# A two-layer hybrid decoder on eight cores: the order of every engine's work from a model of the program instead of from written offsets

## What was changed

The guessed waits (`waits_on`), the bank times (`bank_uses`), `schedule` and all offsets go away. The program is emitted once with a log: every step (the code between two yields) records which semaphore events it needs, which it makes, which PSUM banks it takes, and on TensorE the time of its matmuls at full clock. `order_of` then runs all engines in a model with written durations and one queue for all transfers. Among the steps that are ready on an engine, TensorE takes the one least advanced in its stream (`at`), ScalarE the one that was ready first, with 1.3 us added where its function table would have to be loaded, and the others the one ready first. The program is emitted again in that order. TensorE's units are cut into smaller steps, so a stream can be left between the gate and the up projection of one unit. The third stream's place in the rank is fixed to 7.25 to 8.75 stages. The instructions, the buffers and what waits on what remain.

```diff
-    def schedule(due): ...            # units of both streams, costs, E[u]
-ORDER, E = plan()
+S_FROM, S_TO = 7.25, 8.75
+LASTS = {"act_kd": 0.33, "act_state_cast": 0.53, ..., "pool_kdm": 0.9, ...}
+LASTS_OF = {"act": 0.6, "dve": 0.7, "pool": 1.3}
+TABLE_LOAD = 1.3
+MOVES = {"dma_wcast": 3.2, "dma_wcopy": 1.6, "dma_wscr": 1.6, "dma_xb": 1.7, "dma_x": 0.8, "dma_state": 0.8, ...}
+LANDS = 2.0
+def order_of(steps, used):
...
+    while queue:
+        now, eng = min(queue)
...
+        for p in heads[eng]:
+            ready = can(eng, p, now)
+            if ready is None:
+                continue
+            st = steps[eng][p][done[eng][p]]
+            rank = st.at if eng == "tensor" else ready
+            if eng == "scalar":
+                need = [TABLE[ev[0]] for ev in st.makes if ev[0] in TABLE]
+                rank += TABLE_LOAD if need and need[0] != table else 0.0
+            if best is None or (rank, p) < best[:2]:
+                best = (rank, p, st)
...
+        end = now + (st.work if eng == "tensor" else 0.0)
...
+            elif kind == "dma":
+                end += 0.55 if eng == "gpsimd" else 0.06
+                dma_free = max(dma_free, end + 0.6) + MOVES.get(stem if stem in MOVES else stem[:-1], 0.3)
+                t = dma_free + LANDS
+            elif kind == "pe":
+                t = end + 0.17
+            else:
+                end += lasts(ev[0])
+                t = end + 0.15
...
-def interleave(parts):                # the lowest yielded time first
+def interleave(eng, parts, log, order):
+    if order:
+        for g in parts:
+            next(g)
+        for p in order[eng]:
+            next(parts[p], None)
+        return
...
@@ IN (tensor)
                     else:
                         group((c, s, "g", j), g[:, :], ...)
+                        yield
+                        u = take(e, own[(2 * j + 1) % 3], (c, s, "u", j))
                         group((c, s, "u", j), u[:, :], ...)
@@ ffn (scalar), as in all activities
-                        yield E[(c, s, "IN", j)] + 0.25
+                        yield
                         e.wait_ge(*filled((c, s, "g", j)))
@@ tensor
-                for u in ORDER:
+                interleave("tensor", [units_of(thread_queue(0)), units_of(thread_queue(1)), units_of(sample_queue())], log, order)
@@ build_program
+    log = Log()
+    _, tabs = emit({}, None, log)
+    order, _ = order_of(log.steps, {...})
     for _ in range(2):
-        nc, old = emit(old)
+        nc, old = emit(old, order, Log())
```

More of the change, by code:

```diff
@@ L1 @@
 import math
+from collections import Counter
 from contextlib import ExitStack
@@ L268, in state_units @@
     return out
[L271 to L330, removed]
@@ L333, in bank_uses @@
[L333 to L364, removed]
@@ L387, in thread_queue @@
         for u, cost in us:
-            out.append((u, cost, k + cum / total + lead))
+            out.append((u, k + cum / total + lead))
             cum += cost
     return out
[L393 to L440, removed]
@@ L443, in plan, with sample_queue, __init__ @@
[L443 to L448, removed]
-ORDER, E = plan()
+S_FROM, S_TO = 7.25, 8.75
+def sample_queue():
+    us = state_units()
+    return [(u, S_FROM + (S_TO - S_FROM) * n / len(us)) for n, (u, _) in enumerate(us)]
+class Step:
+    def __init__(self, at):
+        self.at, self.needs, self.makes, self.banks, self.work = at, [], [], [], 0.0
@@ new lines, with lasts @@
+LASTS_OF = {"act": 0.6, "dve": 0.7, "pool": 1.3}
+TABLE = {"act_silu": "silu", "act_siluS": "silu", "act_gate": "silu", "act_gelu": "gelu", "act_exp": "exp", "act_expS": "exp",
+         "act_sqrt": "sqrt", "act_sqrtS": "sqrt", "act_init": "exp"}
+TABLE_LOAD = 1.3
+MOVES = {"dma_wcast": 3.2, "dma_wcopy": 1.6, "dma_wscr": 1.6, "dma_xb": 1.7, "dma_x": 0.8, "dma_state": 0.8, "dma_retp": 0.8,
+         "dma_rot": 3.2, "dma_masks": 0.6}
+LANDS = 2.0
+def lasts(name):
+    return LASTS.get(name, LASTS_OF[name.split("_")[0]])
@@ new lines, in order_of, with push, arm, can @@
+def order_of(steps, used):
+    left, when = Counter(), {}
+    for parts in steps.values():
+        for part in parts:
+            for st in part:
+                left.update(st.makes)
+    waiting, heads, order = {}, {}, {eng: [] for eng in steps}
+    done = {eng: [0] * len(parts) for eng, parts in steps.items()}
+    free, holds, queue, n = {eng: 0.0 for eng in steps}, {}, [], 0
+    dma_free, table = 0.0, None
+    def push(t, eng):
+        queue.append((t, eng))
+    def arm(eng, p, t):
+        parts = steps[eng][p]
+        k = done[eng][p]
+        if k == len(parts):
+            heads[eng].pop(p, None)
+            return
+        st = parts[k]
+        unmet, ready = 0, max(t, st.at if eng != "tensor" else 0.0)
+        for ev in st.needs:
+            ev = used[ev[1]] if ev[0] == "used" else ev
+            if ev in st.makes or (left[ev] == 0 and ev not in when):
+                continue
+            if left[ev]:
+                unmet += 1
+                waiting.setdefault(ev, []).append((eng, p))
+            else:
+                ready = max(ready, when[ev])
+        heads[eng][p] = [unmet, ready]
+        if not unmet:
+            push(max(ready, free[eng]), eng)
+    def can(eng, p, now):
+        unmet, ready = heads[eng][p]
+        if unmet or ready > now + 1e-6:
+            return None
+        st = steps[eng][p][done[eng][p]]
+        for b, _ in st.banks:
+            if b in holds and not when.get(("empty", holds[b]), 1e9) <= now + 1e-6:
+                return None
+        return ready
+    for eng, parts in steps.items():
+        heads[eng] = {}
+        for p in range(len(parts)):
+            arm(eng, p, 0.0)
+    while queue:
+        now, eng = min(queue)
+        queue.remove((now, eng))
+        if now < free[eng] - 1e-6:
+            continue
+        best = None
+        for p in heads[eng]:
+            ready = can(eng, p, now)
+            if ready is None:
+                continue
+            st = steps[eng][p][done[eng][p]]
+            rank = st.at if eng == "tensor" else ready
[4 more added lines that the diff above has]
+                best = (rank, p, st)
+        if best is None:
+            continue
+        _, p, st = best
+        order[eng].append(p)
+        done[eng][p] += 1
+        end = now + (st.work if eng == "tensor" else 0.0)
+        if eng == "scalar":
+            for ev in st.makes:
+                if ev[0] in TABLE and TABLE[ev[0]] != table:
+                    end, table = end + TABLE_LOAD, TABLE[ev[0]]
+        for b, key in st.banks:
+            holds[b] = key
+        for ev in st.makes:
+            kind = ev[0].split("_")[0]
+            if ev[0] == "empty":
+                t = end + 0.15
+            elif kind == "dma":
+                end += 0.55 if eng == "gpsimd" else 0.06
+                stem = ev[0].rstrip("0123456789_")
+                dma_free = max(dma_free, end + 0.6) + MOVES.get(stem if stem in MOVES else stem[:-1], 0.3)
+                t = dma_free + LANDS
+            elif kind == "pe":
+                t = end + 0.17
+            else:
+                end += lasts(ev[0])
+                t = end + 0.15
+            left[ev] -= 1
+            when[ev] = max(when.get(ev, 0.0), t)
+            if not left[ev]:
+                for e2, p2 in waiting.pop(ev, []):
+                    h = heads[e2][p2]
+                    h[0] -= 1
+                    h[1] = max(h[1], when[ev])
+                    if not h[0]:
+                        push(max(h[1], free[e2]), e2)
+                if ev[0] == "empty":
+                    push(max(when[ev], free["tensor"]), "tensor")
+        free[eng] = end
+        arm(eng, p, now)
+        push(end, eng)
+    for eng, parts in steps.items():
+        assert len(order[eng]) == sum(len(part) for part in parts), (eng, [(p, done[eng][p], parts[p][done[eng][p]].needs)
+                                                                            for p in heads[eng]])
+    return order, max(free.values())
@@ L540, in prep_core, with __init__, need, make @@
     return d
+class Log:
+    def __init__(self):
+        self.steps, self.step = {}, None
+    def need(self, name, key):
+        if self.step is not None:
+            self.step.needs.append((name, key))
+    def make(self, name, key):
+        if self.step is not None:
+            self.step.makes.append((name, key))
+    def bank(self, b, key):
+        if self.step is not None:
+            self.step.banks.append((b, key))
+    def work(self, t):
+        if self.step is not None:
+            self.step.work += t
 class Sem:
-    def __init__(self, handle, name, old, by=1):
+    def __init__(self, handle, name, old, log, by=1):
         self.h, self.name, self.by, self.n = handle, name, by, 0
-        self.old, self.new = old, {}
+        self.old, self.new, self.log = old, {}, log
     def inc(self, key=None):
         self.n += self.by
+        self.log.make(self.name, key)
```

(135 more changed lines are left out.)

293 lines of the change are left out of this document (152 added, 141 removed).

## The program it belongs to

```python
for layer in range(2):
    x = layer_norm(ALPHA * x + 0.5 * swiglu(x, ffn1_w_in[layer], ffn1_w_out[layer]), ...)
    if layer == 0:
        m, s = retention_mixer(x, pos, ret_states[0], ret_w_in[0], ret_gn_g[0], ret_w_out[0])
    else:
        m, cb, h = rglru_mixer(x, conv_states[0], lru_states[0], ...)   # 4-tap convolution, gates, linear scan
    x = layer_norm(ALPHA * x + m, ...)
    x = layer_norm(ALPHA * x + 0.5 * swiglu(x, ffn2_w_in[layer], ffn2_w_out[layer]), ...)
# d_model 1024, d_ff 2816, retention: 4 heads of 256 (keys) and 512 (values), d_rnn 1280
```

## The kernel as it stood

| | |
|---|---|
| time, median of 3 runs | 3589.07 us (3380.34 to 3661.49) |
| the profiled execution's own time | 3403.19 us |
| its span, slowest core (core 6) | 3401.7 us |
| spans of all cores | 3344.5 to 3401.7 us |
| mean granted TensorE clock, core 6 | 0.941 |
| PE / PEld / DVE / ACT / POOL busy | 3051.5 / 1396.6 / 1518.0 / 1006.7 / 717.1 us |
| moved by DMA | 575.05 MB, mean 169 GB/s |

### Its profile

The page is one execution under the profiler, slowest core; times in us unless marked ns, Lnnn a source line. Parts: engine busy times, 40 slices in busy tenths (PEclk is TensorE's granted clock), DMA queues, the critical chain, the costliest instruction groups (busy, mean ns, idle before and its releaser), DMA issues.

```text
span 3401.7 us, 50029 instructions; the slowest of 8 cores (3344.5 to 3401.7 us)
## 1 busy us (share of the span) xinstructions
PE 3051.5 (90%) x16106; PEld 1396.6 (41%) x16106; DVE 1518.0 (45%) x2619; ACT 1006.7 (30%) x1556; POOL 717.1 (21%) x791
## 2 busy tenths in 40 slices
PE   8699989998996998799988998999899969997896
PEld 3244434443442443344444443444344434443453
DVE  1144553454146334543145555554651373455633
ACT  1022222222124422342123333332321245226321
POOL 1222231122022222222132113212110120212301
PEclk9888999999997999789999999999999989998998
DMA  9899979769775769689965666666634323333242
GB/s 170 148 173 184 201 149 226 185 165 223 200 181 139 173 153 189 148 217 210 214 175 187 212 211 220 217 224 199 204 122 132 123 88 127 123 127 105 85 143 90
DMA packets 190170, 575.05 MB, mean 169 GB/s; under 512 B 23904, under 2 KB 29024, under 8 KB 189920
## 3 DMA queue, kind: packets, MB, share of 16 engines
q1 hardware_dynamic: 145936, 428.80, 37.7%
q0 software_dynamic: 43984, 143.05, 27.7%
HBM read 574.59 MB, written 140.20 MB: 210 GB/s over the span
## 4 chain that ended last, share of the span: by engine, by line
PE 55%; DMA 22%; DVE 11%; issue 6%; ACT 3%; SPq 1%; POOL 1%; DVEq 0%; ACTq 0%; POOLq 0%
PE ps L820 32%; PE ps L915 16%; DMA ret_s<-s_rc 12%; DMA s_w<-wts 7%; PE ps L1110 2%; DVE s_xa L1675 2%; PE ps L825 1%; DVE s_h L1885 1%; DMA wscr<-s_w 1%; DVE s_xa L1683 1%; DVE s_h L1955 1%; SPq L2277 1%; PE ps L934 1%; DMA s_w<-wscr 1%; DVE s_h L1951 1%
## 5 line engine op out<-in xcount | busy, mean ns | idle before, releaser
L820 PE MATMUL ps<-s_xb,s_w 128*128 128x512 bf16 x6336 | 1472.5, 390 | 103.9 <-ACT s_sa L1305 76.6
L820 PEld LDWEIGHTS ps<-s_xb,s_w 128*128 128x128 bf16 x6336 | 621.4, 100 | 878.8 <-issue 256.3
L915 PE MATMUL ps<-s_h,s_w 128*128 128x512 bf16 x3648 | 850.3, 388 | 51.2 <-DMA s_w<-wts 33.6
L1606 DVE SCALAR_TENSOR_TENSOR s_h<-ps,s_sa 128x512 bf16<-128x512 f32 x352 | 242.5, 689 | 828.6 <-PE ps L820 701.3
L915 PEld LDWEIGHTS ps<-s_h,s_w 128*128 128x128 bf16 x3648 | 360.5, 99 | 501.7 <-issue 119.5
L1305 ACT ACTIVATE s_sa<-ps 128x512 bf16<-128x512 f32 x352 | 209.4, 595 | 728.0 <-PE ps L820 680.5
L2003 POOL DMA_DIRECT2D s_w<-wts x267 | 145.2, 545 | 1090.0 <-PE ps L820 501.0
L1630 DVE SCALAR_TENSOR_TENSOR s_xa<-s_xa,s_pder,ps 128x512 f32<-128x512 f32 x192 | 142.7, 745 | 518.6 <-PE ps L915 517.0
L1328 ACT ACTIVATE s_zq<-s_xa,s_pder 128x512 bf16<-128x512 f32 x192 | 137.9, 721 | 718.4 <-DVE s_xa L1630 628.0
L2064 POOL TENSOR_TENSOR s_lnA<-s_lnA,s_xa 128x512 f32<-128x512 f32 x120 | 157.1, 1309 | 289.3 <-DVE s_xa L1630 279.7
L1110 PE MATMUL ps<-s_xb,s_w 128*128 128x512 bf16 x640 | 159.1, 401 | 26.7 <-DVE s_rc L1892 23.6
(11 more groups left out here) (194 smaller groups left out, 2490.3 us busy)
## 6 DMA issues: line engine op xcount, KB each, us to landing
s_w<-wscr SPq DMA_DIRECT2D x449, 512.0 KB, 4.5
s_w<-wts POOLq DMA_DIRECT2D x259, 512.0 KB, 9.1
wscr<-s_w SPq DMA_DIRECT2D x177, 512.0 KB, 7.1
s_rc<-sret SPq DMA_DIRECT2D x128, 256.0 KB, 3.3
ret_s<-s_rc SPq DMA_DIRECT2D x128, 256.0 KB, 3.9
s_xa<-xT SPq DMA_DIRECT2D x32, 256.0 KB, 8.3
yT<-s_xa SPq DMA_DIRECT2D x32, 256.0 KB, 3.0
s_w<-wscr SPq DMA_DIRECT2D x12, 416.0 KB, 3.4
```

The costliest lines, as they stand in the source:

```text
L820: m = e.matmul(out, l, r, start=n == 0, stop=n == len(pairs) - 1)
L915: m = e.matmul(o[:, :], w[:, (t % 16) * 128:(t % 16 + 1) * 128], src(k), start=k == 0, stop=k == nk - 1)
L1606: e.scalar_tensor_tensor(out=hT[t][:, j, :], in0=pst(key)[:, :], scalar=0.5, in1=sa[t][:, j % 2, :], op0=MUL, op1=MUL).then_inc(*d_h.inc(( ...
```

## Measured

Faster: a run takes 2.5% less time than it did.

The ratio of the time after to the time before is 0.975, with a 95% interval of 0.9702 to 0.9798: 2.5% faster.

The account below looks back on a forecast made before the run. The prediction took TensorE to bound the kernel nearly everywhere, busy 3051 of 3402 us. Its sum was 3403 - 90 (waits for ScalarE and VectorE) - 48 (higher clock) = 3265 us, between 3180 and 3430.

Parts of the forecast that it names:

- TensorE bounds the kernel, and what can move is its idle time: Whole kernel: TensorE busy 3051 of 3402 us; queue order can move its 350 us of idle time and its clock.
- Half of the 180 us of waits for ScalarE and VectorE goes: TensorE's waits at L820, L863, L1110 and L934, about 180 us: ordering by real waits removes half, 90 us.
- The 86 us of waits for weights stay: TensorE's idle time ended by weight transfers, about 86 us: left as it is, DMA engines being 0.93 busy in the first stretch.
- The clock rises with the busy share, 48 us: TensorE's busy 3051 us: mean clock rises from 0.95 by 0.015, which shortens them by about 48 us.
- The other side: In-order queues stand at unready heads where the chip lags the model; transfer waits double, about 3490 us; slower given 0.17.

## Looking back

### Why the prediction was right in its direction and wrong in its terms

The main cause of the 2.5% is the order in which TensorE takes up its streams. Held to its old order of units, with every other engine in the model's order, the kernel took 0.9964 of the time before (0.9930 to 0.9997); with TensorE held to the old order only for the first 450 us, it took 0.9764, all of the gain. About half of it is there when TensorE chooses between whole units, by their real waits: the ratio was then 0.9883. The other half comes with the finer steps, and nearly all of that in some 130 us near the end. Two things were not tried: TensorE's new order with the written offsets on the other engines, whose orders are made to fit it; and the new place of the third stream, the samples' states, by itself.

The forecast was a sum of three terms, from a profiled span of 3403 us: 90 us off TensorE's waits for ScalarE and VectorE, nothing off its waits for weight transfers, 48 us from a higher clock; 3265 us in all, where the kernel took 3286 to 3294. The span that it started from was high, too: two other executions of the kernel before took 3369 and 3380 us. The waits below are those of core 0 before and core 2 after, which have all their matmuls on record.

- *TensorE bounds the kernel, and what can move is its idle time.* Right. Between these two cores the span fell by 90 us, and 62 of them are idle time of TensorE; from core 3 before, which kept a higher clock, it fell by 75.5, and 58 are idle time.
- *Half of the 180 us of waits for ScalarE and VectorE goes.* This is the step that failed most: wrong in size, 24 us in place of 90, and in what it took a wait to be. The largest of them, for ScalarE's silu of a gate projection, did go, from 75.6 to 5.0 us; but waits for the layer norm's output rose from 37.5 to 85.9, and all waits for these two engines went from 236 to 212 us. Each stream is a chain, and removing the wait in front lets TensorE reach the next late link sooner. Moving one claim of a PSUM bank in the kernel before showed the same: the silu wait fell by 44 us and the time by 0.4% (0.1 to 0.8).
- *The 86 us of waits for weights stay.* Wrong. They went from 93.3 to 53.3 us, the largest fall of any kind. The argument was that the DMA engines were 0.93 busy in the first stretch; but the order decides whether TensorE has other work while a slot is filled. At the start this was plainest: before, TensorE stood 13.9 us for the second stream's first weights, and the first stream's output projection came behind them in the queue. Yet that place paid nothing in the end: with the model's order there and the old order behind it, the third layer norm came at 427 us in place of 446 (medians of the cores, against the old order throughout), but the fourth at 679 in place of 674, and the ratio was 0.9990.
- *The clock rises with the busy share, 48 us.* Wrong in size, and idle time is not all that sets the clock here. The 0.87 that it was read from, of the first 283 us, belongs to a core whose granted clock was 0.81 from 140 to 340 us with TensorE busy for 189.9 of these 200 us. TensorE's busy time fell by 28 us between the two cores, of which the earlier one ran at 0.81 from 1422 to 1561 us, and by 17 from core 3 before, which did not. With TensorE's old order kept a core was idle for 349 us and busy for 2987.2; with the new order it was idle for 297 and busy for 2985.7. Over all cores with full records the busy times are 2985 to 2995 and 2983 to 2997 us: less idle time bought next to nothing of the clock.
- *The other side: an in-order queue stands at a head that the model put too early, and the transfer waits double.* It did not come: those waits fell. The model runs TensorE at full clock and all transfers through one queue, and its choice of the next stream paid all the same.

That 3265 lies within 1% of the 3286 measured is luck in part. The terms came to 90 us in place of 138 between these two cores, but the sum also started some 30 us too high (3403 us, where core 0 had 3373), and the two errors nearly cancel. Within the terms, the 40 us off the transfer waits, put at nothing, made up for most of the 66 missing in the second.

### What to carry to other kernels

A wait by name in the list of waits isn't what its removal is worth: two streams that share an engine hand the time to the next link, and a list with the waits summed by kind before and after shows that at once. When orders are made by a model, the order of the bounding engine is the one to test first, by holding it alone to the old order. A lead won at one place counts only if it is still there a stage later, so traces are best compared at moments that both have, and on cores whose granted clock was alike.

### What was not expected of the hardware

In the profiled execution before, the cores of one die ran from 140 to 340 us at a mean granted clock of 0.81 to 0.82, those of the other at 0.94 to 0.96, with the same program. Two stretches of core 6:

```profile
220.00:240.00 20.00, 20.00 (x87) 8.81 (x85) 3.31 (x6) 5.15 (x10) 2.96 (x5) 0.81 0.90 180
240.00:260.00 20.00, 20.00 (x89) 8.88 (x88) 12.86 (x37) 4.95 (x8) 2.63 (x5) 0.81 0.90 157
```

TensorE was busy in all of both, so no pause explains 0.81 here, and no run of this study does. It is not always a whole die: from 1422 to 1561 us cores 0 and 1 ran at 0.81, core 3 of the same die at 0.95 and core 2 at 0.99.

After a pause the records show the lower of the two levels, 1.2 GHz. Core 0 before, behind TensorE's 13.9 us wait at the start, and below it core 2 after at the same place:

```profile
113.12 0.59 PE L863 MATMUL ps<-s_xb,s_w 128*128 128x512 bf16 x1 [13.89 <-DMA s_w<-wts]
113.50 0.63 PE L866 MATMUL ps<-s_xb,s_w 128*128 128x512 bf16 x1
113.93 0.63 PE L863 MATMUL ps<-s_xb,s_w 128*128 128x512 bf16 x1
```

```profile
91.37 17.43 PE L839 MATMUL ps<-s_xb,s_w 128*128 128x512 bf16 x80 [1.41 <-DMA s_w<-wts]
```

Before, matmuls of 512 columns began at 113.50, 113.93 and 114.36 us, 0.43 us apart; after, 80 of them in a row took 17.43 us, 0.22 us each, the level of 2.4 GHz. The Trainium skill has this in "TensorE: Matmul & The Clock Gate" (Part 1: The HAM clock gate): after idle time half of the clock's pulses pass, and under work all of them. These two places agree with it; 0.81 is neither of these two levels.
